# Latent attention: one gate projection computed ahead of the first scores

**Trace summary.** The page is one execution under the profiler, slowest core; times in us unless marked ns, Lnnn a source line. Parts: engine busy times, 40 slices in busy tenths (PEclk is TensorE's granted clock), DMA queues, the critical chain, the costliest instruction groups (busy, mean ns, idle before and its releaser), DMA issues.

```text
span 2685.5 us, 43371 instructions
## 1 busy us (share of the span) xinstructions
PE 2512.4 (94%) x17804; PEld 2395.6 (89%) x17804; DVE 1460.8 (54%) x2239; ACT 788.0 (29%) x1415; POOL 831.8 (31%) x335
## 2 busy tenths in 40 slices
PE   7899999999998899999889999999999898999996
PEld 7779889988987899999887898899899787999996
DVE  5771465464564755255677615645645647353366
ACT  4442112344324311111144421123443343111111
POOL 3113213212433243344421232132224222333343
PEclk9999989999999999999999999999999999999998
DMA  3103212222222122222221121132232221222222
GB/s 137 42 32 98 63 42 89 76 79 93 81 67 91 48 93 81 82 82 83 83 70 43 57 82 54 42 97 81 76 100 79 67 84 56 85 79 86 78 87 98
DMA packets 66092, 204.46 MB, mean 76 GB/s; under 512 B 7984, under 2 KB 16048, under 8 KB 65920
## 3 DMA queue, kind: packets, MB, share of 16 engines
q10 hardware_dynamic: 47808, 174.08, 20.7%
q1 hardware_dynamic: 18112, 27.90, 3.2%
HBM read 190.93 MB, written 11.03 MB: 75 GB/s over the span
## 4 chain that ended last, share of the span: by engine, by line
PE 83%; DVE 10%; DVEq 3%; ACT 1%; issue 1%; DMA 1%; SPq 0%; ACTq 0%
PE job L379 65%; PE aside L442 4%; PE scores L422 3%; PE job L393 3%; PE scores L297 2%; DVE rstd L1117 2%; PE aside L432 2%; PE job L403 1%; DMA raw<-in_w 1%; DVE rstd L1125 1%; PE job L606 0%; PE job L600 0%; DVE q L1128 0%; DVE arena L1200 0%; PE aside L379 0%
## 5 line engine op out<-in xcount | busy, mean ns | idle before, releaser
L379 PE MATMUL job<-arena,w_hi 128*128 128x288 f32 (+1 forms) x9440 | 1708.0, 303 | 15.0 <-DVE q L1384 5.3
L379 PEld LDWEIGHTS job<-arena,w_hi 128*128 128x128 f32 x9440 | 1405.1, 190 | 52.8 <-issue 28.1
L722 POOL TENSOR_TENSOR w_lo<-raw,w_hi 128x1024 fp32r<-128x1024 f32 x331 | 831.6, 2512 | 1838.7 <-ACT w_hi L741 1838.7
L379 PE MATMUL job<-arena,w_lo 128*128 128x288 f32 (+1 forms) x4720 | 1023.9, 296 | 0.0
L379 PEld LDWEIGHTS job<-arena,w_lo 128*128 128x128 f32 x4720 | 768.8, 190 | 0.0
L741 ACT ACTIVATE w_hi<-raw 128x1024 fp32r<-128x1024 f32 x331 | 349.7, 1057 | 1079.9 <-PE job L379 880.0
L1091 DVE TENSOR_TENSOR tmp<-job,rstd 128x576 f32<-128x576 f32 x64 | 48.5, 757 | 226.7 <-PE job L379 226.3
L442 PEld LDWEIGHTS aside<-probT,v 128*128 128x128 f32 x992 | 130.8, 193 | 42.8 <-ACT probT L833 30.8
L442 PE MATMUL aside<-probT,v 128*128 128x128 f32 x992 | 150.5, 283 | 17.6 <-DVE arena L1200 14.7
L422 PE MATMUL scores<-k,q 128*128 128x256 f32 (+9 forms) x320 | 114.3, 443 | 37.5 <-DVE q L1308 15.2
L1600 DVE TENSOR_TENSOR m<-job,m 128x576 f32<-128x576 f32 x48 | 36.4, 758 | 199.0 <-PE job L379 199.0
(11 more groups left out here) (170 smaller groups left out, 2047.9 us busy)
## 6 DMA issues: line engine op xcount, KB each, us to landing
raw<-in_w ACTq DMA_DIRECT2D x332, 512.0 KB, 3.5
bias<-in_bias SPq DMA_DIRECT2D x16, 256.0 KB, 2.7
x<-in_x SPq DMA_DIRECT2D x4, 576.0 KB, 8.5
cs<-in_rope SPq DMA_DIRECT2D x4, 576.0 KB, 3.6
out_o_bandk<-k SPq DMA_DIRECT2D x8, 288.0 KB, 3.4
out_o_bandv<-tmp SPq DMA_DIRECT2D x8, 288.0 KB, 3.6
out_y<-x SPq DMA_DIRECT2D x4, 576.0 KB, 2.8
bias<-in_mem SPq DMA_DIRECT2D x8, 256.0 KB, 4.1
```

What stands on the lines that cost most here:

```text
L379: mm = pe.matmul(ps[0:m, po:po + nn], w[:, s, c:c + m], x[:, k, so:so + nn], start=(k == 0 and w is WHI and x is hl[0]), stop=(k == kt - 1 ...
L722: nc.gpsimd.tensor_tensor(WLO[:, u % RING, :], RAWS[:, u % RAW, :], WHI[:, u % RING, :].bitcast(F32), ALU.subtract).then_inc(lo_done, 1)
```

**Old kernel.**

| | before |
|---|---|
| median of 3 runs | 2676.71 us (2675.31 to 2680.89) |
| span of the profiled execution | 2685.5 us, mean granted TensorE clock 0.974 |
| TensorE matmul (PE) | 2512.4 us, 94% |
| VectorE (DVE) | 1460.8 us, 54% |
| ScalarE (ACT) | 788.0 us, 29% |
| GpSimd (POOL) | 831.8 us, 31% |
| chain that ended last | PE 83%, DVE 10%, DVEq 3% |

**Task.**

```python
u = rms_norm(x, P['g_pre_mix'][l])
z = jnp.einsum('bsd,de->bse', u, P['w_in'][l])
zq, zkv, zpe, rq, rk, rv, rg, cq, ck, cv, zg = split_cols(z)
q_a = jnp.einsum('bsr,rhd->bshd', rms_norm(zq, P['g_mla_q'][l]), P['w_mla_uq'][l])
ckv = rms_norm(zkv, P['g_mla_kv'][l])
kv = jnp.einsum('bkr,rhd->bkhd', ckv_all, P['w_mla_ukv'][l])
k_nope, v_a = kv[..., :MLA_NOPE], kv[..., MLA_NOPE:]
o_a = mla_prompt(q_nope, q_pe, k_nope, kpe_all, v_a)      # softmax attention
br_a = jnp.einsum('bse,ed->bsd', o_a.reshape(B, S, -1), P['w_br_a'][l])
gates = jax.nn.sigmoid((zg + P['b_gate'][l]).astype(jnp.float32)).astype(x.dtype)
gates = gates.reshape(B, S, N_BRANCH, D_MODEL)
merged = gates[:, :, 0] * br_a + gates[:, :, 1] * br_b + gates[:, :, 2] * br_c
```

**Change tried.** Gate 2 of branch A is computed in head 0 after the new keys and before the first scores, into `aside`. VectorE scales it into `M[:, 2]`, the tile that later takes the branch's own product of that gate; the query latents that lay there have been used by then. In the branch the projection of gate 2 is left out, and ScalarE applies the sigmoid to `M[:, 2]` in place. TensorE waits, before the first scores, for all evictions but the gate's, and before the transposes of the values for that one too. The stream of weights is put in the new order.

```diff
@@ -134,6 +134,7 @@
 for _i, _step in ((0, 0), (0, 3), (1, 1)):
     PLAN_MEM[_i].remove((1, _step))
 MEM_FIRST = [(0, 0), (0, 1), (1, 0), (0, 2)]
+GATE_ASIDE = 2
 
 HALVES = [(0, HALF, 0), (512, HALF, HALF)]
 
@@ -520,12 +521,12 @@
                 def last_output_split():
                     pe.wait_ge(out_free, l * ITEMS + n["item"] + 1)
 
-                def branch(wait_input, after=None, ahead=0):
+                def branch(wait_input, after=None, ahead=0, aside=None):
 
 
                     for e2 in range(KT // 2):
                         for e in (2 * e2, 2 * e2 + 1):
-                            if e >= ahead:
+                            if e >= ahead and e != aside:
                                 project(unit(), KT, U_HL)
                         if e2 == 0:
                             wait_input()
@@ -561,7 +562,8 @@
                         yield from project_by_k(s, QR, ZQ_HL)
                         wait_ready()
                         yield from project_by_k(s, CR, CKV_HL, at_col=QR * P)
-                        yield 0
+                        project(unit(), KT, U_HL, aside=True)
+                        yield 1
                     else:
                         yield from project_by_k(s, CR, CKV_HL, at_col=QR * P)
                         yield
@@ -573,7 +575,7 @@
 
                 heads = [dict(q=Q[:, h % 2], k=h % 2, rows=QK + MASKS, tiles=Q_TILES, vs=h % 2) for h in range(MLA_HEADS)]
                 attend_fed(heads, pieces_mla, FEED_MLA)
-                branch(last_output_split, ahead=2)
+                branch(last_output_split, ahead=2, aside=GATE_ASIDE)
 
 
                 chunks = V_TOKENS + [(SEQ, DEC, 4)]
@@ -864,11 +866,13 @@
                         ins = act.activation(U_HL[0][:, k + j], M[:, k + j], ACT.Copy)
                     ins.then_inc(rounded, 1)
 
-                def branch(b, after=None, ahead=0):
+                def branch(b, after=None, ahead=0, aside=None):
                     first = n["job"] - ahead
                     for e in range(KT):
-                        gate = GATES_EARLY[e] if b == 1 and e < ahead else TMP[:, e % 2]
-                        if e >= ahead:
+                        gate = GATES_EARLY[e] if b == 1 and e < ahead else M[:, e] if e == aside else TMP[:, e % 2]
+                        if e == aside:
+                            evicted()
+                        elif e >= ahead:
                             place()
                             n["job"] += 1
                             evicted()
@@ -915,14 +919,21 @@
                         n["job"] += jobs
                     return step
 
+                def keys_and_gate():
+                    n["job"] += 1
+                    place()
+                    n["job"] += 1
+
                 def steps_mla(h):
                     if h == MLA_HEADS:
                         return [count(1, 1)] * 2
+                    if h == 0:
+                        return [count(1, 1), count(1), keys_and_gate, count(1)]
                     return [count(1, 1), count(1), count(1), count(1)]
 
                 heads = [dict(tiles=Q_TILES, bias=False, o=(h // 2, h % 2 * 64, h % 2 * 64 + 64)) for h in range(MLA_HEADS)]
                 attend(heads, steps_mla, PLAN_MLA)
-                branch(0, ahead=2)
+                branch(0, ahead=2, aside=GATE_ASIDE)
 
                 def placed(after=0):
                     place()
@@ -1225,13 +1236,13 @@
                 def merged(k):
                     is_ready(lows(lambda i: M[:, i], None, U_HL, k, k + 2))
 
-                def branch(first, after=None, ahead=0, last=False, early=()):
+                def branch(first, after=None, ahead=0, last=False, early=(), aside=None):
 
                     for e in range(KT):
-                        gate = early[e] if e < len(early) else TMP[:, e % 2]
+                        gate = early[e] if e < len(early) else M[:, e] if e == aside else TMP[:, e % 2]
                         if e % 2 == 0:
                             for j in range(2):
-                                if e + j >= ahead:
+                                if e + j >= ahead and e + j != aside:
                                     scale_job(TMP[:, j])
                             if last and e == KT - 2:
 
@@ -1313,6 +1324,8 @@
                         v.tensor_tensor(halves(K[0:NOPE, b, 0:NT]), job_halves(s, 0, NOPE), halves(rstd_c[0:NOPE, :]),
                                         ALU.mult)
                         free(v.tensor_tensor(halves(vT[:, 0:NT]), job_halves(s), halves(rstd_c[:, :]), ALU.mult))
+                        if h == 0:
+                            scale_job(M[:, GATE_ASIDE], aside=True)
 
                     def past_keys_values():
 
@@ -1338,7 +1351,7 @@
                 dve.drain()
                 wait_stores()
                 dve.sem_inc(phase_done, 1)
-                branch(True, ahead=2)
+                branch(True, ahead=2, aside=GATE_ASIDE)
 
 
                 dve.wait_ge(r_loaded, (l + 1) * 16 * RET_LOADS)
@@ -1809,13 +1822,13 @@
         w = a["w_in"][l]
         cols = lambda c: w_tile(w[:, c:c + P])
 
-        def branch(b, wb, ahead=0):
+        def branch(b, wb, ahead=0, aside=None):
             for e in range(ahead):
                 add(cols(zg + b * D + e * P))
             for e in range(0, KT, 2):
-                if e >= ahead:
-                    add(cols(zg + b * D + e * P))
-                    add(cols(zg + b * D + (e + 1) * P))
+                for j in (e, e + 1):
+                    if e >= ahead and j != aside:
+                        add(cols(zg + b * D + j * P))
                 add(w_tile(wb[:, e * P:(e + 1) * P]), w_tile(wb[:, (e + 1) * P:(e + 2) * P]))
 
         pe_w = w[:, zpe:zpe + ROPE]
@@ -1827,7 +1840,9 @@
         for h in range(MLA_HEADS):
             uq = a["w_mla_uq"][l][:, h]
             add(w_tile(np.concatenate([uq, swapped(uq[:, NOPE:])], 1)), w_tile(a["w_mla_ukv"][l][:, h]))
-        branch(0, a["w_br_a"][l])
+            if h == 0:
+                add(cols(zg + GATE_ASIDE * P))
+        branch(0, a["w_br_a"][l], aside=GATE_ASIDE)
         for p in range(2):
             add(cols(rq + p * P))
             add(cols(rk + p * P))
```

**Estimate beforehand.** PE was taken as bound by a wait around the first scores and by its own work in the branch. Per layer 6.3 + 1.7 = 8.0 us, 16 us for two: 2676.7 - 16 = 2660.7, predicted 2661 us, range 2655 to 2668.

**After the run.** About level: a run takes 0.41% less time than it did.

The kernel after takes 2666.42 us (median of 4 runs, 2665.79 to 2667.21) against 2676.01 us for the kernel before (2675.03 to 2680.89). The ratio is 0.9959, with a 95% interval of 0.9948 to 0.9971: 0.4% faster. The forecast was 2661.

What follows compares the result with a forecast made beforehand.

Steps and rivals of the forecast that it cites:

- The branch saves a gate's PE time: In the branch, where PE is busy throughout, leaving out one gate of 48 matmuls takes 6.3 us off the path.
- The hole, the wait of 5.70 us ahead of the scores, absorbs the projection: Before head 0's first scores, PE idles 5.70 us while VectorE finishes queries and keys; the gate projection goes there.
- The scores come 0.6 us later: Ahead of the second layer's first scores, the gate ends at about 1409.2 us, so they come 0.6 us later.
- The clock comes back: From first scores to eviction of head 1's keys, 6.1 us falls by about half, 3.0 us, at full clock.
- a new wait of 0.5 us: Transposes of the values wait for the gate's eviction on VectorE, about 0.75 us, partly hidden by scores; 0.5 us taken.
- What that was worth: Head 1's keys come 2.0 us earlier by PE; 1.7 us counted, since VectorE shares that stretch.
- The rhythm of the later heads: Later scores and gate's eviction upset VectorE and PE: 1.4 us lost in each of 16 heads, about 2683 us; slower 0.03.
- 0.6 us had been held back as a margin: At head 1's keys, 1.7 us a layer was counted of the 2.0 us by PE, as VectorE shares the stretch.
- the case in which the clock does not come back: After the filled hole, only the clock fails to recover: some 2666 us remain; no separate chance given.

**Why the direction and the range held, and the gain was over-sized.**

The main cause of the gain: one gate projection of 48 matmuls left the branch, where PE has no idle time, and now runs while PE waited for VectorE ahead of the first scores. The changed stage shrank from 170.3 and 169.5 us (a second profile of the kernel before) to 164.1 and 164.0 us in the two layers, 11.7 us in all; the timed gain was 9.6 us, 2676.01 to 2666.42.

- The branch saves a gate's PE time, 6.3 us a layer: right. From the eviction of head 1's keys to gate 3 in the branch it is 6.3 us less in the first layer and 6.5 us less in the second, between the first profile of before and the profile after.
- The hole, the wait of 5.70 us ahead of the scores, absorbs the projection: right. With the early gate cut to 6 of its 48 matmuls the scores came 7.70 us after the previous job's end, against 7.74 with all 48; PE stood still for 6.89 us of that, the clock fell to half, and the stages grew to 165.2 and 165.9 us.
- The scores come 0.6 us later: wrong, and this step failed. They came 2.0 us later (7.74 us after the previous job's end, against 5.70). The early job lets ScalarE prepare the next weights at once, so GpSimd's operation of 2.39 us starts 0.20 us ahead of a VectorE copy which had taken 0.46 us and now took 2.51, ending 0.32 us after GpSimd. With that copy moved ahead of the reciprocal, the scores followed the gate without a wait, 6.24 us after the previous job's end, which is the forecast's 0.6 us; the stage lost another 1.5 to 1.7 us a layer, and on one chip the time was 2663.26 us against 2666.93. The Trainium skill (SBUF — State Buffer, section "Who interferes with whom") says that a copy can hold the port pair which VectorE shares with GpSimd, and that whoever issues first has it for the whole instruction while the other waits; the trace agrees, with 2.51 us against 0.46.
- The clock comes back, and the stretch from the scores to head 1's keys shrinks to about 3.5 us with a new wait of 0.5 us in it: nearly right in size. It took 3.31 us; the wait for the gate's eviction is hidden behind VectorE's lateness, and is 0.19 us once the copy is moved. PE ran the scores at 1.00 after a wait of 1.35 us, and at 0.50 after one of 5.70. The Trainium skill (TensorE: Matmul & The Clock Gate, Part 1) describes this, idle time lowering the clock and activity restoring it.
- What that was worth: over-sized. The forecast took 6.1 us for this stretch before the change from one execution, whose span of 2685.5 us is longer than any timed run of that kernel. In a second execution, span 2678.2 us, it took 5.73 us in the first layer and 4.90 in the second, as the clock rose earlier. With the hole filled by matmuls whose result is not used, and the gates left in place, the kernel was 0.9992 of before (0.9982 to 1.0003): the clock alone is at most a few microseconds.
- The rhythm of the later heads, feared as the way to slower, did not suffer: the stretch that holds them and the start of the branch shrank by the gate's own time.

So 16 us were forecast. The late scores cost 2 x 1.4 = 2.8 us of them, and the other terms came out about 1 us better, as 0.6 us had been held back as a margin: that gives the 14.2 us between the first profiles. Of these about 2.5 (14.2 less 11.7) belong to that one long execution; 1.5 of it is the stretch behind the first scores, 6.07 us in both layers there and 5.73 and 4.90 in the second execution. The gap left between 11.7 us in the stage and the 9.6 to 10.2 us of the timed comparisons stays open; it is smaller than the 5 us by which two executions of the kernel after differ outside the stage. The forecast also named some 2666 us for the case in which the clock does not come back. That the measured 2666.42 us falls on that figure is chance, as the clock did come back.

**What to carry to other kernels.**

Work for a saturated engine that is independent of a wait can be moved into that wait; price it as the time that leaves the saturated stage, less what the end of the wait moves. Then look at what the moved job starts early on other engines: here the preparation of the next weights landed on a short VectorE copy, one of the steps that the wait was for. And take the worth of a clock drop from more than one execution.

**What the runs showed of the hardware that was not expected.**

A VectorE copy of only 4 x 576 elements was held for over 2 us by a GpSimd operation that began about 0.2 us ahead of it, in both layers of both profiles of the kernel after (2.51 us), and again at 2.45 and 2.48 us in the kernel with the short gate. A reciprocal of 3.75 us and operations with one operand in PSUM went on at their usual length beside GpSimd. In the other order the copy lost nothing: moved ahead of the reciprocal it began 0.16 us before a GpSimd operation and took 0.46 us, and that operation took 2.56 us in place of about 2.4.

The trace of the kernel before already held the same collision elsewhere. Of 62 conversions of 128 x 576 elements on VectorE, the 55 that began while a GpSimd weight operation ran took 2.49 or 2.50 us, and the 7 that did not took 0.46. Their group on the page of that profile, with 140.3 us busy and a mean of 2264 ns:

```profile
L1080 DVE CAST arena<-tmp 128x576 fp32r<-128x576 f32 x62 | 140.3, 2264 | 4.6
```

So the delay of the copy could have been looked for before the change, by asking where GpSimd's next weight operation would fall.

One program moves by several microseconds from execution to execution: 23 runs of the kernel before on one chip lay between 2674.67 and 2685.42 us, and two profiles of the kernel after, with the changed stages equal within 0.2 us, had spans of 2664.0 and 2658.9 us.
